# Two transformer blocks on one core: order of weight splits, evictions and one bank in the first block

## The diff under test

Five edits, all in the first block. On TensorE, the first gate column of the second layer takes bank 7 and no longer a bank of the ring. On ScalarE, the copy of the last unit's turned probabilities stands ahead of that turn's splits; and in the first layer's merge the splits that stood after the copies of merged values 1, 3, 5 and 7 stand ahead of the waits for 0, 2 and 4 and behind the last. On VectorE, the splits of unit `last_u - 3` stand behind the evictions of the four logits.

```diff
@@ TensorE, first_block
                 def gate_block(j):
-                    column(AT["g", l, j], ring_take("g", l, j)[:, 0:w], lambda kt: XH[l][:, kt, t], lambda kt: XL[l][:, kt, t])
+                    out = take(7, "g", l, j) if l == 1 and j == 0 else ring_take("g", l, j)
+                    column(AT["g", l, j], out[:, 0:w], lambda kt: XH[l][:, kt, t], lambda kt: XL[l][:, kt, t])
@@ ScalarE, loop over units
+                    if u >= last_u - 1 and u + 1 <= last_u:
+                        keys_on_partitions(u + 1)
                     if items:
                         hi_upto(ahead(half_of(*items[-1]), lead + (items[-1][0] == "gv")))
                     if u == last_gate:
                         tables(LN_EXP)
-                    if 0 <= u + 1 <= last_u:
+                    if 0 <= u + 1 < last_u:
                         keys_on_partitions(u + 1)
@@ ScalarE, merged values
                 for i in range(KT):
+                    if i % 2 == 0 and i < 6 and l == 0:
+                        hi_upto(k0 + 33 + i // 2 + lead)
                     act.wait_ge(mg_ready, 8 * l + i + 1)
                     A(XH[l][:, i, t], mg[:, i, :], ACT.Copy).then_inc(xh_ready, 1)
                     n.next(xh_ready)
-                    if i % 2 == 1 and l == 0:
-                        hi_upto(k0 + 33 + i // 2 + lead)
+                if l == 0:
+                    hi_upto(k0 + 36 + lead)
@@ VectorE, loop over units
-                    if items:
+                    if items and u != last_u - 3:
                         lo_upto(ahead(AT[items[-1][0], l, items[-1][1]], lead + (items[-1][0] == "gv")))
...
                             v.tensor_scalar(LG[:, i, :], bank_of("lg", l, i)[:, :], vec("gab", 4 * l + i), None,
                                             ALU.add).then_inc(free("lg", l, i), 1)
+                        if items:
+                            lo_upto(ahead(AT[items[-1][0], l, items[-1][1]], lead + (items[-1][0] == "gv")))
```

## The computation

```python
def trunk_layer(...):
    z = split_columns((rmsnorm(x, pre_g) * (1 + scale) + shift) @ w_in)
    zc = split_columns((rmsnorm(xc, pre_g) * (1 + scale_c) + shift_c) @ w_in)
    y_mla, yc_mla = mla_branch(...)        # softmax attention, 8 heads, 128 queries at a time
    y_pool = pool_branch(z, pool_w, pool_scale)
    y_gla, yc_gla = gla_branch(...)        # its decays come from log_sigmoid(z['gla_af'] @ af_w2 + af_b)
    out = merge_branches(z, y_mla, y_pool, y_gla, w_branch_mla, w_branch_pool, w_branch_gla, w_out)
    x = x + gate * rmsnorm(out, post_g)
...
def merge_branches(zz, y_mla, y_pool, y_gla, w_bm, w_bp, w_bg, w_out):
    gates = jax.nn.sigmoid(zz['merge'].astype(jnp.float32)).astype(y_mla.dtype)
    g_mla, g_pool, g_gla = jnp.split(gates, N_BRANCH, axis=-1)
    merged = g_mla * (y_mla @ w_bm) + g_pool * (y_pool @ w_bp) + g_gla * (y_gla @ w_bg)
    return merged @ w_out
```

## Baseline

| | before |
|---|---|
| median of 3 runs | 1505.2 us (1503.99 to 1505.57) |
| profiled execution: time, span | 1507.88 us, 1506.1 us |
| TensorE matmul busy | 1434.5 us, 95% |
| TensorE weight load busy | 1245.0 us, 83% |
| VectorE busy | 918.4 us, 61% |
| ScalarE busy | 732.1 us, 49% |
| chain that ended last | PE 84%, DVE 7%, ACT 5%, issue 1%, DMA 1% |

### One profiled run, no edit

How to read it: one execution, slowest core, us unless ns; L and a number is a source line. 1 busy time by engine, 2 the same in 40 slices (tenths; PEclk the granted TensorE clock), 3 DMA queues, 4 the chain that set the end, 5 groups by cost and what they waited for, 6 DMA issues and landing times.

```text
span 1506.1 us, 23916 instructions
## 1 busy us (share of the span) xinstructions
PE 1434.5 (95%) x9936; PEld 1245.0 (83%) x9936; DVE 918.4 (61%) x1532; ACT 732.1 (49%) x1184; POOL 96.0 (6%) x125
## 2 busy tenths in 40 slices
PE   4999999899999997999999998999999989999997
PEld 2666766788887784787899998979999989899997
DVE  4454764255464626487367758778776568966642
ACT  4433333432425335454454655776445468844442
POOL 0200000000000021000000020001221000112200
PEclk9999999899999999999999999999999999999999
DMA  9333433122223352232254555425666725456661
GB/s 346 129 103 118 140 119 120 56 84 84 71 84 112 96 198 73 98 102 81 71 164 145 183 194 205 146 83 179 196 195 220 232 81 181 141 184 195 196 188 51
DMA packets 58843, 212.59 MB, mean 141 GB/s; under 512 B 6448, under 2 KB 7728, under 8 KB 58736
## 3 DMA queue, kind: packets, MB, share of 16 engines
q1 hardware_dynamic: 57408, 205.29, 41.2%
q0 software_dynamic: 1328, 5.77, 1.1%
HBM read 209.98 MB, written 1.05 MB: 140 GB/s over the span
## 4 chain that ended last, share of the span: by engine, by line
PE 84%; DVE 7%; ACT 5%; issue 1%; DMA 1%; SPq 0%; POOL 0%; ACTq 0%; DVEq 0%; POOLq 0%
PE B L664 54%; PE B L682 7%; PE B L1122 7%; PE B L809 3%; ACT WH L1323 2%; DVE WL L1949 2%; PE B L1103 1%; PE B L889 1%; PE B L1133 1%; PE B L876 1%; PE B L694 1%; DMA RAW<-wstream 1%; PE B L1003 1%; PE B L1093 1%; PE B L743 1%
## 5 line engine op out<-in xcount | busy, mean ns | idle before, releaser
L1949 DVE TENSOR_TENSOR WL<-RAW,WH 128x1024 fp32r<-128x1024 f32 x336 | 410.7, 1231 | 303.4 <-ACT WH L1323 303.0
L664 PE MATMUL B<-XH,WH 128*128 128x256 f32 (+1 forms) x1584 | 501.0, 316 | 3.9 <-DVE ZG L2094 2.5
L664 PE MATMUL B<-XH,WL 128*128 128x256 f32 (+1 forms) x1584 | 485.4, 306 | 0.0
L664 PE MATMUL B<-XL,WH 128*128 128x256 f32 (+1 forms) x1584 | 485.3, 306 | 0.0
L1323 ACT ACTIVATE WH<-RAW 128x1024 fp32r<-128x1024 f32 x336 | 346.1, 1052 | 105.4 <-DMA RAW<-wstream 105.2
L664 PEld LDWEIGHTS B<-XH,WH 128*128 128x128 f32 x1584 | 299.3, 189 | 31.1 <-issue 8.1
L664 PEld LDWEIGHTS B<-XL,WH 128*128 128x128 f32 x1584 | 299.0, 189 | 21.2 <-issue 6.0
L664 PEld LDWEIGHTS B<-XH,WL 128*128 128x128 f32 x1584 | 299.0, 189 | 16.2
L682 PE MATMUL B<-XH,WH 128*128 128x256 f32 (+1 forms) x208 | 70.5, 339 | 18.7 <-DVE XL L2018 10.4
L1122 PE MATMUL B<-HH,WH 128*128 128x256 f32 x304 | 84.3, 277 | 0.0
L1122 PE MATMUL B<-HL,WH 128*128 128x256 f32 x304 | 84.3, 277 | 0.0
(11 more groups left out here) (345 smaller groups left out, 2502.1 us busy)
## 6 DMA issues: line engine op xcount, KB each, us to landing
RAW<-wstream SPq DMA_DIRECT2D x384, 512.0 KB, 3.6
X<-x_t SPq DMA_DIRECT2D x4, 512.0 KB, 5.9
SW<-small POOLq DMA_DIRECT2D x2, 896.0 KB, 8.4
SW<-small POOLq DMA_DIRECT2D x2, 768.0 KB, 7.4
BT<-rel POOLq DMA_DIRECT2D x1, 1024.0 KB, 15.1
X<-consts POOLq DMA_DIRECT2D x1, 768.0 KB, 8.8
out_t<-X SPq DMA_DIRECT2D x3, 256.0 KB, 2.4
BT<-rel POOLq DMA_DIRECT2D x1, 512.0 KB, 11.0
```

The lines of the kernel that those rows point to most:

```text
L664: last = mm(out, w, x, start=i == 0, stop=i == len(pairs) - 1)
L1949: v.tensor_tensor(lo_of(h), raw_of(h), hi_of(h).bitcast(f32), ALU.subtract).then_inc(lo_ready, 1)
```

## Measured

The edit hardly moved the run time (-0.23%).

| | before | after |
|---|---|---|
| median of 20 runs each | 1505.51 us (1501.65 to 1507.79) | 1502.77 us (1497.7 to 1506.23) |
| ratio | | 0.9977, 95% interval 0.9968 to 0.9986 |
| profiled execution: span | 1506.1 us | 1502.0 us |
| mean granted clock of the profiled execution | 0.982 | 0.984 |
| TensorE busy | 1434.5 us | 1432.9 us |

A forecast was written before the change was run, and what follows sets the result against it. It took TensorE's own work plus short waits in its order as the bound: 1.7 + 1.0 + 0.9 + 0.8 = 4.4 us of waits and 2.5 us of clock, 1505.2 - 6.9 = 1498.3 us, range 1493.5 to 1502.0.

The forecast's parts named there:

- The logits' wait: First layer's logits: TensorE's 1.74 us stand goes once VectorE's split follows the evictions; about 1.7 us off.
- The clock at the logits: First layer's logits: low clock falls into or just after the wait; up to 4 us return without it, 2.5 counted.
- The last probabilities: TensorE's 1.5 us wait for the last transposed probabilities: copying them one split earlier removes 1.0 us.
- The weight half ahead of the output projection: TensorE's wait for one weight half there: splitting while ScalarE waits for merged values removes about 0.9 us.
- The second layer's first gate: TensorE's wait for this gate's bank: bank 7 is long free, so using it removes 0.8 us.
- The strongest way to a slower kernel: Splits put back leave TensorE waiting for weights in a merge, then a second low-clock stretch: about 1509 us; slower 0.05.

## Review

### Why the prediction was wrong

The forecast was 1498.3 us, a gain of 6.9 us made of 4.4 us of waits and 2.5 us of clock; measured were 1502.77 us, ratio 0.9977, or 3.5 us (2.1 to 4.8). The main cause of the measured gain is that three waits of TensorE became shorter, 3.1 us in all by the traces. The clock, which was to add 2.5 us, added nothing that the timed runs show, and the wait ahead of the output projection, which was to add 0.9 us, stayed.

- **The logits' wait, forecast 1.7 us: right in mechanism.** The first layer's logits are four products in two PSUM banks, evicted by VectorE. TensorE stood 1.74 us until VectorE, busy with a weight split, evicted the first two. With the split behind the evictions it stands 0.36 us, a gain of 1.4.
- **The clock at the logits, forecast 2.5 us: this step failed.** The forecast tied the low clock to the wait, since it began "into or just after" it. With VectorE's split behind the logits' evictions as the only change, the wait fell to 0.4 us, the clock in the 35 us around the logits was still 0.90 (0.85 before), and the ratio was 0.9999. The cause is in the products themselves: they contract over 16 of 128 rows. With all 128 rows contracted (the logits are then other numbers), the clock there stayed at 1.00 with no wait between the products and with one of 1.37 us alike, and the kernel took 1498.65 and 1499.0 us, ratios 0.9959 and 0.9966. At 16 rows the traces with the long wait have 0.85, 0.87 and 0.90 there, those without it 0.90, 0.90 and 0.95, so the wait may lengthen the low stretch; one trace of each does not settle it. The second layer's logits had the low clock too, though TensorE had no idle time in the 22 us up to and around them (0.84 over 21 us before, 0.92 after, 1.00 with 128 rows). Across the timed runs the mean clock was 0.9842 after, against 0.9853 and 0.9854 in runs of before timed apart from them on two chips. Some of what came back at one place was lost at another: in the profiled pair the window from 210 to 235 us was at 1.00 before and at 0.93 after, with the same waits.
- **The last probabilities, forecast 1.0 us: right.** The wait fell from 1.47 to 0.53 us.
- **The weight half ahead of the output projection, forecast 0.9 us: this step failed too.** The trace named the weight split as the releaser, and the forecast took that as it stood. The real wait was for a PSUM bank: the third column takes the bank of a merge product that VectorE evicts only after the last merge product has ended. With ScalarE's splits in the merge moved as the only change, the half was ready 1.5 us early and TensorE stood 0.94 us as before; with the third column in another bank the wait was gone.
- **The second layer's first gate, forecast 0.8 us: right.** Its wait of 0.83 us is gone.
- **Not in the sum:** one ring turn fewer in the second layer shifts the banks of its merge, whose first gate had waited 0.53 us for the bank of the weighted values, and now stands 0.15 us. That gains nothing: the wait for `KD` 9 us later, which VectorE ends, grew from 0.62 to 1.00 us.

The waits come to 1.4 + 0.9 + 0.8 = 3.1 us, inside the ratio's 2.1 to 4.8. Each single part is too small for the times to show; they are read from the traces. In the two profiled executions the span fell by 4.1 us: TensorE's busy time by 1.6 us (1434.5 to 1432.9, at a mean clock of 0.984 against 0.982), and the time in which it was not busy by 2.5 us. These 2.5 us are the waits' 3.1 and 0.2 us of another wait, less 0.8 us left of first weights that landed later (14.1 us against 12.8).

The strongest way to a slower kernel, late weights in a merge followed by a low clock, did not come: the trace after has no new wait for a weight half.

The Trainium skill, "TensorE: Matmul & The Clock Gate", section "What's actually happening", says that one and the same kernel starts with a different number of products at the low clock from run to run. Over the whole execution the runs here vary too: the kernel after ran with mean clocks from 0.980 to 0.989, at 1506.23 us and 1498.29 us. The same page, in "Why this matters for your kernels", advises against long idle gaps between bursts of products. No such gap stood at the logits: in the trace after the second layer's window was at 0.92 with TensorE busy for all of its 21 us.

### What to carry to other kernels

A low clock beside a wait is not yet caused by the wait: look at which products run there, above all those over few rows, and change the one without the other before counting on a return. A wait's named releaser is the one that came last by the profile; where the same product also takes over a bank, look for the eviction that began just before it. A wait that goes counts only if the next wait on the same engine does not grow by as much. And where runs differ by more than the change is worth, compare times at the same granted clock, with the waits of the traces beside them.

### What the runs showed of the hardware that had not been expected

Products over 16 rows in float32 went with a granted clock below 1.00 at both places of all six kernels that have them, four products each; the same products over 128 rows ran at 1.00 at both places in both kernels, and raised the mean clock of the timed runs from 0.9854 to 0.9878. Whether zero-filled weights, which would keep the logits as they are, do the same was not tried. Around equal waits of 3.3 us, which ended at 910.10 us before and at 903.71 us after, the clock was low for different lengths: from 895 us on it was 0.92 over 22 us before, and 0.83 over 20 us after.
